# Low parts of the FFN's weight tiles written by an accumulating DMA

### What is the reference?

```python
def conv_ffn(h, prefix, w_up, conv_w, conv_b, w_down):
    up = h @ w_up                                   # 1024 -> 2 * 2816
    c, new_state = causal_dwconv(up, prefix, conv_w, conv_b)
    g, u = c[..., :D_FF], c[..., D_FF:]
    return (jax.nn.silu(g) * u) @ w_down, new_state # 2816 -> 1024
...
    xp = xp + fp
    xs = xs + fs
y_prompt = rmsnorm(xp, norm_final_w)
```

### What does the change do?

For the FFN's tiles VectorE no longer writes the low part. ScalarE writes the high part, as before, and then the raw tile rounded to float32r and negated into a new ring of four, `w_low`. GpSimd then issues a DMA for that tile that adds the raw tile onto it. TensorE waits for that DMA, by one semaphore for each place in the ring, and reads the low part from `w_low`. Tiles before the FFN are as they were. Five setup semaphores are joined into one, `set_up`, with counts in place of names.

```diff
+        w_low = sb("w_low", [P, W_RING, KT, P], F32R, three)
...
+        def wait_lo(eng, n):
+            if n >= FFN_FIRST:
+                turn = n // W_RING - (FFN_FIRST + (n - FFN_FIRST) % W_RING) // W_RING
+                eng.wait_ge(lo_added(n), 16 * (turn + 1))
+            else:
+                eng.wait_ge(w_lo_ready, n + 1)
...
+            def add_lo(n):
+                kt = TILES[n]["kt"]
+                pool.wait_ge(w_hi_ready, n + 1)
+                pool.wait_ge(sem("w_neg_ready"), n - FFN_FIRST + 1)
+                pool.dma_start(w_low[:, n % W_RING, 0:kt, :], w_raw[:, n % W_RING, 0:kt, :].bitcast(F32R), accum_op=ALU.add
+                               ).then_inc(lo_added(n), 16)
...
             for step, uses, latest in NUMBERED:
                 kind, arg = step[0], step[1] if len(step) > 1 else None
+                if kind == "tile" and FFN_FIRST <= arg + 2 < len(TILES):
+                    add_lo(arg + 2)
...
-                    pe.wait_ge(w_lo_ready, n + 1)
+                    wait_lo(pe, n)
...
-                    w_h, w_l = w_hi[:, n % W_HI_RING, k, :], w_lo[:, n % W_RING, k, :]
+                    w_h, w_l = w_hi[:, n % W_HI_RING, k, :], low(n)[:, k, :]
...
                 act.activation(w_hi[:, n % W_HI_RING, 0:kt, :], w_raw[:, n % W_RING, 0:kt, :],
                                ACT.Copy).then_inc(w_hi_ready, 1)
+                if n >= FFN_FIRST:
+                    if n == FFN_FIRST:
+                        act.wait_ge(tile_done, CO_FIRST + 1)
+                        act.wait_ge(sem("mv_saved"), 16)
+                        act.wait_ge(sem("mk_saved"), 16)
+                    if n >= FFN_FIRST + W_RING:
+                        act.wait_ge(tile_done, n - W_RING + 1)
+                    act.activation(w_low[:, n % W_RING, 0:kt, :], w_raw[:, n % W_RING, 0:kt, :],
+                                   ACT.Copy, scale=-1.0).then_inc(sem("w_neg_ready"), 1)
...
             def split_lo(n):
-                if n >= len(TILES):
+                if n >= FFN_FIRST:
                     return
```

More of the change, by code:

```diff
@@ L138 @@
 VALUES = range(TILE["mem", "value", 0], TILE["mem", "value", KT - 1] + 1)
+FFN_FIRST = TILE[FFN_ORDER[0]]
 def make_schedule():
@@ L647, in wait_taken, with low, lo_added @@
             eng.wait_ge(free[slot], n + 1)
+        def low(n):
+            return (w_low if n >= FFN_FIRST else w_lo)[:, n % W_RING, :, :]
+        def lo_added(n):
+            return sem(f"lo_added{n % W_RING}")
+        def wait_lo(eng, n):
[4 more added lines that the diff above has]
+                eng.wait_ge(w_lo_ready, n + 1)
         def wait_tile_out(eng, n):
@@ L855, in _ @@
         def _(pool):
[L856 to L862, removed]
+            pool.memset(rel[BUCKETS:BUCKETS + 1, :], NEG).then_inc(sem("set_up"), 1)
+            pool.wait_ge(sem("set_up"), 1)
+            pool.memset(norm_area[:, 0:P], 1.0).then_inc(sem("set_up"), 1)
+            pool.memset(eps[:, :], EPS).then_inc(sem("set_up"), 1)
+            pool.memset(q_rows[:, :, :, :], 0.0).then_inc(sem("set_up"), 1)
+            pool.memset(new_bias[:, :, :], NEG).then_inc(sem("set_up"), 1)
+            pool.memset(pre[:, 0:2], 0.0).then_inc(sem("set_up"), 1)
             pool.wait_ge(w_loaded[2], 16)
@@ L895, in _ @@
                     pool.dma_start(sc, dist_vec[0:HEADS, :]).then_inc(sem("dist_saved"), 16)
-                    pool.wait_ge(sem("q_rows_zero"), 1)
+                    pool.wait_ge(sem("set_up"), 4)
                     for h in range(HEADS - 1):
@@ L912, in _ @@
                     pool.wait_ge(sem("near_ready"), 2)
-                    pool.wait_ge(sem("new_bias_neg"), 1)
+                    pool.wait_ge(sem("set_up"), 5)
                     for g in range(GROUPS):
@@ L1065, in last_half @@
                 if half == 0 and part == 0:
-                    pe.wait_ge(w_lo_ready, LAST + 1)
+                    wait_lo(pe, LAST)
                     wait_tile_out(pe, LAST - 2)
@@ L1071, in last_half @@
                 for k in range(4) if part == 0 else range(4, kt):
-                    w_h, w_l = w_hi[:, LAST % W_HI_RING, k, :], w_lo[:, LAST % W_RING, k, :]
+                    w_h, w_l = w_hi[:, LAST % W_HI_RING, k, :], low(LAST)[:, k, :]
                     pe.matmul(out, w_h, hi[:, k, cols], start=(k == 0), stop=False)
@@ L1107, in _ @@
                     pe.wait_ge(sem("bias_loaded"), 32)
-                    pe.wait_ge(sem("rel_set"), 1)
+                    pe.wait_ge(sem("set_up"), 1)
                     wait_empty(pe, uses[0])
@@ L1350, in _ @@
             act.preload_act_table_set("natural_log_exp_and_others")
-            act.wait_ge(sem("constants_set"), 1)
+            act.wait_ge(sem("set_up"), 2)
             act.activation(ones[:, :], norm_area[:, 0:P], ACT.Copy).then_inc(sem("ones_set"), 1)
@@ L1395, in _ @@
                 elif kind == "norm":
-                    act.wait_ge(sem("constants_set"), 2)
+                    act.wait_ge(sem("set_up"), 3)
                     width = N_MEM if arg == "mem" else HALF
@@ L1441, in _ @@
                     act.wait_ge(sem("pre_set"), 3 * (arg + 1))
-                    act.wait_ge(sem("pre_zero"), 1)
+                    act.wait_ge(sem("set_up"), 6)
                     if arg:
@@ L1824, in _ @@
                     wait_tile_out(dve, TILE["in", "u", arg])
-                    dve.wait_ge(sem("pre_zero"), 1)
+                    dve.wait_ge(sem("set_up"), 6)
                     dve.wait_ge(sem("mix_prefix_loaded"), 16)
```

### What does the profiler show before the change?

How to read it: one execution, slowest core, us unless ns; L and a number is a source line. 1 busy time by engine, 2 the same in 40 slices (tenths; PEclk the granted TensorE clock), 3 DMA queues, 4 the chain that set the end, 5 groups by cost and what they waited for, 6 DMA issues and landing times.

```text
span 878.5 us, 17322 instructions
## 1 busy us (share of the span) xinstructions
PE 859.9 (98%) x6980; PEld 810.9 (92%) x6980; DVE 511.3 (58%) x953; ACT 331.2 (38%) x606; POOL 86.0 (10%) x193
## 2 busy tenths in 40 slices
PE   7999999999999999999999999999999999999995
PEld 7888878789999999877999999999999999999994
DVE  6444346677584732465455887752587743677743
ACT  6301143465453611354344443421243422343442
POOL 2320000000000000000000221200121200122100
PEclk9999999999999999999999999999999999999998
DMA  9798698731134555498232332332332233322322
GB/s 304 253 347 301 225 324 319 240 98 48 51 98 136 173 202 186 168 346 326 65 97 72 97 96 74 96 97 73 96 96 75 87 85 94 96 97 72 101 63 101
DMA packets 47840, 131.23 MB, mean 149 GB/s; under 512 B 5683, under 2 KB 8247, under 8 KB 47506
## 3 DMA queue, kind: packets, MB, share of 16 engines
q1 hardware_dynamic: 45760, 124.40, 43.4%
q0 software_dynamic: 1712, 5.62, 1.8%
q10 hardware_dynamic: 290, 0.12, 0.1%
HBM read 123.12 MB, written 7.00 MB: 148 GB/s over the span
## 4 chain that ended last, share of the span: by engine, by line
PE 83%; DVE 1%; ACT 0%; issue 0%; DVEq 0%
PE proj L1040 63%; PE proj L997 3%; PE proj L1057 2%; PE proj L1059 2%; PE proj L1058 2%; PE score L1243 2%; PE score L1209 1%; PE T L1085 1%; PE T L1228 1%; PE score L1278 1%; PE proj L1180 1%; PE proj L1264 1%; PE proj L1143 1%; PE score L1264 1%; PE score L1297 0%
## 5 line engine op out<-in xcount | busy, mean ns | idle before, releaser
L1340 ACT ACTIVATE w_hi<-w_raw 128x1024 fp32r<-128x1024 f32 (+1 forms) x128 | 132.9, 1039 | 189.5 <-PE proj L1040 160.7
L1645 DVE TENSOR_TENSOR w_lo<-w_raw,w_hi 128x1024 fp32r<-128x1024 f32 (+1 forms) x128 | 154.0, 1203 | 37.8 <-ACT w_hi L1340 37.8
L1040 PE MATMUL proj<-a_hi,w_hi 128*128 128x272 f32 (+1 forms) x738 | 159.7, 291 | 6.1 <-DVE w_lo L1668 6.1
L1040 PE MATMUL proj<-a_hi,w_lo 128*128 128x272 f32 (+1 forms) x738 | 157.9, 288 | 0.0
L1040 PE MATMUL proj<-a_lo,w_hi 128*128 128x272 f32 (+1 forms) x738 | 157.9, 288 | 0.0
L1040 PE MATMUL proj<-d_hi,w_hi 128*128 128x272 f32 x704 | 145.2, 287 | 0.0
L1040 PE MATMUL proj<-d_hi,w_lo 128*128 128x272 f32 x704 | 144.8, 288 | 0.0
L1040 PE MATMUL proj<-d_lo,w_hi 128*128 128x272 f32 x704 | 144.6, 287 | 0.0
L1040 PEld LDWEIGHTS proj<-a_hi,w_hi 128*128 128x128 f32 x738 | 118.6, 190 | 12.5 <-DVE w_lo L1668 6.1
L1040 PEld LDWEIGHTS proj<-a_lo,w_hi 128*128 128x128 f32 x738 | 118.8, 190 | 0.0
L1040 PEld LDWEIGHTS proj<-a_hi,w_lo 128*128 128x128 f32 x738 | 118.1, 190 | 0.0
(11 more groups left out here) (299 smaller groups left out, 1228.0 us busy)
## 6 DMA issues: line engine op xcount, KB each, us to landing
w_raw<-in_w_up SPq DMA_DIRECT2D x44, 512.0 KB, 3.6
w_raw<-in_w_in SPq DMA_DIRECT2D x21, 512.0 KB, 3.9
early_pages<-in_cache_k SPq DMA_DIRECT2D x32, 256.0 KB, 5.8
pages<-in_cache_v SPq DMA_DIRECT2D x32, 256.0 KB, 5.5
c_pages<-in_cache_mem_k SPq DMA_DIRECT2D x16, 512.0 KB, 6.7
c_pages<-in_cache_mem_v SPq DMA_DIRECT2D x16, 512.0 KB, 5.9
w_raw<-in_w_down SPq DMA_DIRECT2D x16, 448.0 KB, 3.3
pages<-in_cache_k SPq DMA_DIRECT2D x24, 256.0 KB, 5.3
```

The source lines that it names most:

```text
L1040: mm = pe.matmul(tile_banks(n)[:, half, 0:width], wt, act[:, k, half * HALF:half * HALF + width], start=(k == 0 and a == 0), stop=(k == w[ ...
L1340: act.activation(w_hi[:, n % W_HI_RING, 0:kt, :], w_raw[:, n % W_RING, 0:kt, :], ACT.Copy).then_inc(w_hi_ready, 1)
L1645: dve.tensor_tensor(w_lo[:, n % W_RING, 0:kt, :], w_raw[:, n % W_RING, 0:kt, :], w_hi[:, n % W_HI_RING, 0:kt, :].bitcast(F32), ALU.subtrac ...
```

### How fast was the old version?

| what | value |
|---|---|
| median of 3 runs | 880.09 us (879.45 to 881.73) |
| span of the profiled execution | 878.5 us |
| TensorE busy | 859.9 us, 98% |
| VectorE busy | 511.3 us, 58% |
| ScalarE busy | 331.2 us, 38% |
| GpSimd busy | 86.0 us, 10% |
| high parts of all weight tiles, ScalarE, 128 instructions | 132.9 us, 1039 ns each |
| low parts of all weight tiles, VectorE, 128 instructions | 154.0 us, 1203 ns each |
| DMA queue of the weight loads (q1), share of 16 engines | 43.4% |
| DMA queue of GpSimd (q0), share of 16 engines | 1.8% |

### Did it help?

Slower: a run takes 0.73% more time than it did.

The changed kernel took 886.91 us (median of 3 runs, 885.51 to 887.13), against 880.09 us before (879.45 to 881.73). The ratio is 1.0073, with a 95% interval of 1.0049 to 1.0096: 6.8 us slower. The profiled executions have spans of 878.5 and 885.4 us, 6.9 us apart.

The account below looks back on a forecast made before the run. The prediction took TensorE alone to set the pace in the FFN, busy for all 40.00 us of the stretch shown. Its terms summed as 880.1 + 0 + 0 + 0 = 880.1 us, with a range of 878.8 to 888.

Parts of the forecast that it names:

- the case called likeliest: Whole kernel: time stays within 0.3% of the kernel before, given a chance of 0.63.
- removing VectorE's 1.2 us per tile is worth nothing: FFN: taking the 1.22 us subtraction per tile off VectorE, about 80 us in all, gains 0, as TensorE never idles.
- ScalarE's second copy costs nothing: FFN: a second 1.05 us copy per tile takes ScalarE from 15.4 to about 22.5 us in 40, costing 0.
- the sum lands after 4.5 to 7 us: FFN: the accumulating DMA of 512 KB takes 4.5 to 7 us, against 3.2 us estimated for a plain one.
- the DMA engines have room for the traffic: FFN: DMA engines are busy 0.29 of the stretch shown, which leaves room for the added transfers.
- TensorE's deadline leaves it 7.7 us: FFN: from ScalarE's negative done at 648.0 to TensorE wanting that tile at 655.7, the DMA has 7.7 us.
- The way in which it could end slower: FFN: sums land after some 10 us, tiles take 7.1 us for 5.96, 44 up tiles cost 50 us, 930 us total.

### Why was the prediction right in its range and wrong in its likeliest case?

The prediction was 880.1 us with a range of 878.8 to 888. The time, 886.9 us, is inside it, but the case called likeliest, no change within 0.3%, did not come: the kernel is 0.73% slower, and to slower by over 0.3% the prediction had given 0.30. That the time is inside the range is in part luck: 3.1 of the 6.9 us (1.5 + 2.3 - 0.7, below) come from terms that the prediction does not have.

**Main cause.** Of the 6.9 us between the two spans 3.8 us come with sums that landed after TensorE wanted them. With the same DMAs issued but nobody waiting for them the stretch with the FFN took 427.88 us, and with ScalarE's negative written first, so that the DMA was issued 1.09 us sooner, it took 427.89 us, against 431.68 us with the change and 426.42 us before. Of the 3.8 us TensorE lost 3.1 directly at five late landings. The other 0.7 us are a slower pace between 746 and 826 us, 126.1 ns from one weight load to the next for 125.0 in those two kernels; they go with the late landings, by a way that is not shown. These are figures of one execution each. In the medians of all executions, each against the kernel before in the same measurement, the two edits gave back 2.6 and 3.5 us of the 6.8, and the intervals of their ratios (1.0033 to 1.0072 and 1.0026 to 1.0056) overlap that of the change (1.0049 to 1.0096): it is the traces that show the cause.

**That removing VectorE's 1.2 us per tile is worth nothing** was right. VectorE lost 75 us of work and no tile of the FFN came sooner; TensorE had no idle time there before.

**That ScalarE's second copy costs nothing** was right as to its load: with the negative written and no DMA, and with neither of them, the stretch with the FFN took 427.89 and 427.88 us. As a link ahead of the DMA the copy does cost: written before the high part and not behind it, it let the sums land in time and the kernel took 883.6 us, against 886.9.

**That the sum lands after 4.5 to 7 us** was right for the tiles of 512 KB: 4.5 to 7.0 us, median 5.3 (the tiles of 448 KB from 4.2). But the two plain transfers of GpSimd that it was set beside, 396 KB in 2.7 us and 1024 KB in 4.7, were quick ones: other 1024 KB from GpSimd took 6.9 and 9.8 us in the same kernel. The Trainium skill, in "DMA: Bandwidth & Descriptors", "Anatomy of one DMA — SWDGE (gpsimd) path", fits a plain DMA of this path as 2.0 us plus the bytes at 436 GB/s, an estimate of 3.2 us for 512 KB. The one plain DMA of 512 KB that GpSimd issues, among the loads at the start, landed after 5.0 us before the change and 5.4 us with it, so no run here shows the 3.2 us. The adding one took 2.1 us more than that estimate, and each of its bytes held the DMA engines for twice as long as a loaded byte.

**That the DMA engines have room for the traffic** held as far as TensorE goes, which waited for no weight load in the FFN. Their busy share there rose from 0.29 to 0.78, and the load of an up tile took 5.1 us for 3.6.

**That TensorE's deadline leaves it 7.7 us** is the step that failed. The number is the time from the end of the negative copy to TensorE's need of the tile, read off one up tile among up tiles and taken for all 68. Among up tiles it held: of 7.6 us the DMA's issue took 0.5 and the landing 5.3, and 1.8 us were left. But a down tile of 896 rows takes 5.26 us and not 5.96, and ScalarE is still late from the up tile before it. Where up tiles give way to down tiles, at 705 us, the DMA was issued at 709.65, 4.33 us after the read-out began, and two short tiles later, at 715.5, TensorE wanted it: 5.9 us, and the landing took 6.41. At the start of the FFN the read-out of the first up tile waits for the norm, ScalarE is late from that, and the landing took 6.95 us where 6.0 were left. The other two waits are at the second change from up to down tiles and among the last short down tiles.

**What the prediction left out.** Two terms are not in its sum at all. The closing drain of GpSimd took 4.31 us in place of 2.02, 2.3 us more and behind the last result; it was back at 2.02 us with the accumulating DMAs taken out, and what it depends on stays open. And the matmuls of the FFN follow at 125.19 ns in place of 124.73 where nothing waits for a sum, which makes 1.5 us over 3,168 of them. A kernel that differs from the one before only in a second ring for the FFN's low parts, which VectorE still writes, in five setup semaphores joined into one and in the code around them has all of this 1.5 us (881.7 us against 880.0). The changed kernel came to the FFN 0.65 us sooner, and 3.8 + 1.5 + 2.3 - 0.7 = 6.9 us.

**The way in which it could end slower** was named rightly, a sum that lands too late, but for the wrong tiles: all 44 up tiles at 10 us, 930 us in all. With each tile's DMA cut in two, the second half landed 7.7 us (median) behind the first issue in place of 5.3 us, and the kernel took 904.3 us with 19 waits: the cliff was there, and among up tiles 1.8 us away.

### What carries over to other kernels?

Work out the time left for a producer at every seam of the schedule, where tile lengths change and where an engine is late from the stage before, and not in the middle of the longest stage: here the middle mostly had 1.8 us to spare, and late sums at the start of the FFN, at the two changes from up to down tiles and near the end cost 3.1 us of waiting. When a transfer needs only one of two copies, make that copy first: here it gave back 3.8 us of the stretch with the FFN. Moving work off an engine that TensorE doesn't wait for bought nothing here, and the new DMAs had a price at the end of the program too, 2.3 us, which the sum over stages doesn't show.

### What did the runs show of the hardware that was not expected?

- An accumulating DMA from SBUF to SBUF held the DMA engines for 0.68% of the span per MB, a plain load for 0.33%. In a window of 2 us in which nothing else moved, the engines were full at 162 GB/s, with its bytes counted once.
- The same bytes in twice as many DMAs of 64 partitions took 33.2% of the DMA engines for 25.3%, and the loads beside them 6.5 us for 5.1.
- GpSimd's drain at the end took 2.02, 4.80, 4.31 and 1.86 us with 24, 58, 92 and 160 DMAs issued, the same to the nanosecond in kernels with the same number.
- TensorE's pace, without a wait and at a granted clock of 1.00, was 124.73 ns per matmul over 376 us in one program and 125.19 ns in four others that differ from it in where the low part lies and in their code, at a DMA share of 0.28 as at 0.78. In the changed kernel it went from 125.0 to 126.1 ns between two stretches of up tiles, with a late landing in between.
